# Expert weights of a mixture-of-experts block through two DMA queues instead of one

### Which function is being tuned?

```
x = x + (sigmoid(g_a) * y_a + sigmoid(g_b) * y_b) @ W_o
h = RMSNorm(x)
top_v, top_i = top_k(h @ router_w + router_b, 4);  top_w = softmax(top_v)
for each expert e, for its tokens:
    hm = h @ w1[e] + b1[e]                  # w1[e]: 1024 x 2048, 8 MiB
    gate, up = min(hm[:, :1024], 7), clip(hm[:, 1024:], -7, 7)
    y = ((up + 1) * gate * sigmoid(1.702 * gate)) @ w2[e] + b2[e]    # w2[e]: 1024 x 1024, 4 MiB
x = x + sum over the 4 experts of top_w * y
```

### What does the change do?

SyncE's queue now carries the first matrices alone, and at the end the second matrix of the last expert. The second matrices of experts 1 to 30 (but for the first half of expert 1, which was held in its own buffer before too) are issued by ScalarE into its own queue: both halves of expert e+1 right after ScalarE has waited for the end of TensorE's work with expert e's second matrix and has moved the upper half of its product out of PSUM. The last expert's second matrix goes into the buffer of the even experts' first matrix, W1B, once TensorE has used that buffer for the last time, in four transfers of 4, 2, 1 and 1 k-tiles (2, 1, 0.5 and 0.5 MiB) in place of two of 4.

```diff
--- before.py
+++ after.py
@@ -42,6 +42,7 @@
 W1_TILES, W2_TILES = 2, 4
 W1_CHUNKS, W2_CHUNKS = KT // W1_TILES, KT // W2_TILES
 SPLIT = ((0, 1), (0, 3))
+TAIL = (0, 4, 6, 7)
 WARM = 10
 SCRATCH = 256
 EPS = 1e-6
@@ -167,6 +168,7 @@
         mergedT = view(W1B, (KT - 1) * 2 * FF, KT, SEQ)
         w1b_sb = view(W1B, 0, KT, 2 * FF)
         w1_of = (w1b_sb, w1_sb)
+        w2_last = view(W1B, 0, KT, D)
 
         xT = view(HT, 0, KT, P)
         gate_sb, up_sb = HT[:, 1024:1536], HT[:, 1536:2048]
@@ -242,6 +244,7 @@
         w1_in = [[sem(f"w1{'ab'[a]}_in{i}") for i in range(W1_CHUNKS)] for a in range(2)]
         w2_in = [sem(f"w2_in{i}") for i in range(W2_CHUNKS)]
         held_in = sem("held_in")
+        tail_in = [sem(f"tail_in{i}") for i in range(len(TAIL))]
         stored = [sem(f"stored{n}") for n in range(2 * TT)]
 
         consts, consts2 = sem("consts"), sem("consts2")
@@ -327,9 +330,9 @@
 
             def load_experts(c):
 
-                def load_w1(j, a):
-
-                    for i in range(W1_CHUNKS):
+                def load_w1(j, a, chunks=range(W1_CHUNKS)):
+
+                    for i in chunks:
                         k = W1_TILES * i
 
                         sp.wait_ge(w1_used[a], (j + PAIRS * c) * KT + (k + W1_TILES))
@@ -383,23 +386,19 @@
                     sp.wait_ge(w1_used[1], KT)
                     first_w1(1, 2, 2)
                 else:
+                    sp.wait_ge(w2_used, c * (PAIRS * 2 * KT) + KT)
                     load_w1(0, 0)
                     load_w2(0, 0)
                     load_w1(0, 1)
                 load_w1(1, 0)
                 load_w1(1, 1)
-                load_w2(0, 1, range(1, W2_CHUNKS) if isinstance(c, int) else range(W2_CHUNKS))
-                load_w1(2, 0)
-                load_w2(1, 0)
-                load_w1(2, 1)
-                load_w2(1, 1)
-                load_w2(2, 0)
-                with sp.Fori(2, PAIRS - 1) as j:
-                    load_w1(j + 1, 0)
-                    load_w2(j, 1)
-                    load_w1(j + 1, 1)
-                    load_w2(j + 1, 0)
-                load_w2(PAIRS - 1, 1)
+                with sp.Fori(2, PAIRS) as j:
+                    load_w1(j, 0)
+                    load_w1(j, 1)
+                sp.wait_ge(w1_used[0], c * (PAIRS * KT) + (PAIRS + 1) * KT)
+                for k, end, landed in zip(TAIL, TAIL[1:] + (KT,), tail_in):
+                    i, at = k // W2_TILES, k % W2_TILES * D
+                    sp.dma_start(w2_last[:, k:end, :], expert_w2[EXPERTS - 1, i, :, at:at + (end - k) * D].rearrange("p (k n) -> p k n", k=end - k)).then_inc(landed, 16)
 
             load_experts(0)
             sp.wait_ge(count_ready, 1)
@@ -650,28 +649,34 @@
                 act.wait_ge(gate_ready, e + 1)
                 act.activation(sg_sb, gate_sb, ACT.Sigmoid, scale=ALPHA).then_inc(esig_ready, 1)
 
-            def expert_out(e, a):
-
+            def expert_out(j, c, a, chunks):
+
+                e = (j + PAIRS * c) * 2 + a
                 act.wait_ge(act_tr, e + 1)
                 act.activation(actT, ATP[:, :].rearrange("p (j s) -> p j s", s=P), ACT.Copy).then_inc(actT_ready, 1)
 
                 act.wait_ge(w2_used, e * KT + 2 * KT)
                 act.activation(y_sb[a * CH:(a + 1) * CH, 1, :], YP[CH:P, :], ACT.Copy).then_inc(y_high, 1)
-
-            def two_experts(j, c, last):
+                for i in chunks:
+                    k = W2_TILES * i
+                    act.dma_start(w2_sb[:, k:k + W2_TILES, :], expert_w2[ds(j * 2 + a + 1, 1), i, :, :].rearrange("a p (k n) -> p (a k) n", k=W2_TILES)).then_inc(w2_in[i], 16)
+
+            def two_experts(j, c, last, first=False):
                 pair = j + PAIRS * c
                 sigmoid(pair * 2 + 1)
-                expert_out(pair * 2, 0)
+                expert_out(j, c, 0, range(1, W2_CHUNKS) if first else () if last else range(W2_CHUNKS))
                 if not last:
                     sigmoid(pair * 2 + 2)
 
                 act.wait_ge(pickw_tr, pair + 1)
                 act.activation(comb, CTP[:, 0:SEQ].rearrange("p (t s) -> p t s", s=P), ACT.Copy).then_inc(comb_ready, 1)
-                expert_out(pair * 2 + 1, 1)
+                expert_out(j, c, 1, () if last else range(W2_CHUNKS))
 
             def experts(c):
                 sigmoid(c * EXPERTS)
-                with act.Fori(0, PAIRS - 1) as j:
+                if isinstance(c, int):
+                    two_experts(0, c, False, True)
+                with act.Fori(1 if isinstance(c, int) else 0, PAIRS - 1) as j:
                     two_experts(j, c, False)
                 two_experts(PAIRS - 1, c, True)
 
@@ -991,8 +996,9 @@
                             last = pe.matmul(dst[g * CH:(g + 1) * CH, :], xT[:, k, a * CH:(a + 1) * CH], w1_of[a][:, k, at:at + 512], start=False, stop=True, skip_group_check=True)
                     last.then_inc(w1_used[a], 1)
 
-            def expert_y(pair, a):
-
+            def expert_y(j, a, c, tail=False):
+
+                pair = j + PAIRS * c
                 e = pair * 2 + a
                 pe.wait_ge(act_ready, e + 1)
                 for q in range(4):
@@ -1006,12 +1012,14 @@
                 pe.matmul(YP[:, :], sel[a].bitcast(part32), b2_parts.bitcast(part32), start=True, stop=True)
                 pe.wait_ge(actT_ready, e + 1)
                 for k in range(KT):
-                    src = held_sb if first and a == 1 and k < W2_TILES else w2_sb
-                    if first and a == 1 and k == 0:
+                    src = w2_last if tail else held_sb if first and a == 1 and k < W2_TILES else w2_sb
+                    if tail:
+                        if k in TAIL:
+                            pe.wait_ge(tail_in[TAIL.index(k)], c * 16 + 16)
+                    elif first and a == 1 and k == 0:
                         pe.wait_ge(held_in, 16)
                     elif k % W2_TILES == 0:
-
-                        pe.wait_ge(w2_in[k // W2_TILES], e * 16 + (0 if k == 0 and not first else 16))
+                        pe.wait_ge(w2_in[k // W2_TILES], (j * 2 + a + (EXPERTS - 1) * c) * 16 + (0 if k == 0 and not first else 16))
                     g, q = divmod(k, 4)
                     for i in range(2):
                         last = pe.matmul(YP[i * CH:(i + 1) * CH, :], actT[:, q, g * CH:(g + 1) * CH], src[:, k, 512 * i:512 * i + 512], start=False, stop=True, skip_group_check=True)
@@ -1029,7 +1037,7 @@
                     gather(pair + 2)
 
                 pe.wait_ge(added, pair * 4 + 4)
-                expert_y(pair, 0)
+                expert_y(j, 0, c)
                 if not last:
 
                     pe.wait_ge(up_ready, pair * 2 + 2)
@@ -1039,7 +1047,7 @@
                 for t in range(TT):
                     ins = pe.transpose(CTP[:, t * P:(t + 1) * P], pick_w[:, t, :], ident[:, :])
                 ins.then_inc(pickw_tr, 1)
-                expert_y(pair, 1)
+                expert_y(j, 1, c, last)
 
                 pe.wait_ge(comb_ready, pair + 1)
                 pe.wait_ge(y_low, pair * 2 + 2)
```

### Where does the old version spend its time?

One profiled execution on the slowest core, in us unless ns is written; L12 is line 12 of the kernel. 1 busy time (PEld: TensorE's weight loads), 2 busy tenths in 40 slices (PEclk: granted clock), 3 DMA queues, 4 the chain that ended last, 5 costly groups with the idle time before them and its releaser, 6 DMA issues.

```text
span 1123.2 us, 12921 instructions
## 1 busy us (share of the span) xinstructions
PE 1039.6 (93%) x5144; PEld 487.1 (43%) x5144; DVE 315.1 (28%) x645; ACT 141.6 (13%) x244; POOL 16.0 (1%) x49
## 2 busy tenths in 40 slices
PE   8999999999999999999989989898989898989896
PEld 5888985443434343434333333333424242424232
DVE  5676533212121212121212121212122121312121
ACT  2266312100000000000000000000000000000000
POOL 1101000000000000000000000000000000000000
PEclk9999999999999999999999999999999999999999
DMA  8705949899969999999999999999999999999995
GB/s 331 268 30 206 334 170 401 363 425 428 428 265 405 430 428 429 427 429 428 429 428 429 428 428 428 428 428 429 428 429 428 429 428 428 428 428 428 429 428 199
DMA packets 45899, 432.24 MB, mean 385 GB/s; under 512 B 5137, under 2 KB 14386, under 8 KB 21042
## 3 DMA queue, kind: packets, MB, share of 16 engines
q1 hardware_dynamic: 45874, 431.90, 92.2%
HBM read 430.83 MB, written 1.05 MB: 385 GB/s over the span
## 4 chain that ended last, share of the span: by engine, by line
PE 56%; DMA 38%; SPq 1%; ACT 1%; DVE 1%; issue 1%; POOL 0%; ACTq 0%; DVEq 0%
DMA W<-in_expert_w 38%; PE bank L991 18%; PE bank L1017 14%; PE bank L736 8%; PE bank L955 5%; PE bank L888 2%; PE bank L1049 2%; PE bank L766 1%; ACT W1B L656 1%; SPq L336 1%; PE bank L712 1%; PE bank L777 1%; PE bank L786 1%; PE bank L865 1%; PE bank L999 1%
## 5 line engine op out<-in xcount | busy, mean ns | idle before, releaser
L1017 PE MATMUL bank<-W,W1B 128*64 128x512 f32 x1008 | 227.6, 600 | 32.4 <-ACT W1B L656 28.6
L991 PE MATMUL bank<-W1B,HT 128*64 128x512 f32 x1024 | 227.3, 595 | 20.9 <-DMA W1B<-in_expert_w 20.9
L991 PE MATMUL bank<-W,HT 128*64 128x512 f32 x1024 | 225.5, 595 | 5.0 <-DMA W<-in_expert_w 5.0
L1408 DVE TENSOR_SCALAR HT<-bank 128x512 f32<-128x512 f32 x32 | 22.1, 692 | 446.8 <-PE bank L991 446.8
L1017 PEld LDWEIGHTS bank<-W,W1B 128*64 128x64 f32 x1008 | 71.0, 137 | 171.4 <-issue 157.0
L991 PEld LDWEIGHTS bank<-W1B,HT 128*64 128x64 f32 x1024 | 72.2, 137 | 167.5 <-issue 143.2
L991 PEld LDWEIGHTS bank<-W,HT 128*64 128x64 f32 x1024 | 71.2, 137 | 151.0 <-issue 137.2
L651 ACT ACTIVATE YB<-HT 128x512 f32<-128x512 f32 x32 | 20.2, 631 | 569.0 <-DVE HT L1408 569.0
L1049 PE MATMUL bank<-OT,YB 128*128 128x512 f32 x128 | 58.7, 601 | 13.3 <-DVE OT L1427 13.3
L1427 DVE COPY OT<-bank 64x512 f32<-64x512 f32 x32 | 21.9, 683 | 171.1 <-PE bank L1017 171.1
L955 PEld LDWEIGHTS bank<-W1B,H 128*128 128x128 f32 x480 | 54.7, 192 | 12.2 <-issue 12.2
(11 more groups left out here) (211 smaller groups left out, 725.1 us busy)
## 6 DMA issues: line engine op xcount, KB each, us to landing
W<-in_expert_w SPq DMA_DIRECT2D x127, 2048.0 KB, 24.3
W1B<-in_expert_w SPq DMA_DIRECT2D x62, 2048.0 KB, 31.2
W<-in_w_in SPq DMA_DIRECT2D x8, 1024.0 KB, 11.9
W<-in_w_in SPq DMA_DIRECT2D x2, 2048.0 KB, 17.3
W1B<-in_expert_w SPq DMA_DIRECT2D x4, 1024.0 KB, 8.4
W<-in_w_o SPq DMA_DIRECT2D x2, 2048.0 KB, 12.6
W1B<-in_w_in SPq DMA_DIRECT2D x1, 2048.0 KB, 25.1
HELD_W<-in_expert_w SPq DMA_DIRECT2D x1, 2048.0 KB, 13.9
```

The lines of the kernel that those rows point to most:

```text
L991: last = pe.matmul(dst[g * CH:(g + 1) * CH, :], xT[:, k, a * CH:(a + 1) * CH], w1_of[a][:, k, at:at + 512], start=False, stop=True, skip_g ...
L1017: last = pe.matmul(YP[i * CH:(i + 1) * CH, :], actT[:, q, g * CH:(g + 1) * CH], src[:, k, 512 * i:512 * i + 512], start=False, stop=True, ...
L1408: dve.tensor_scalar(gate_sb, GATE[:, :], LIMIT, None, ALU.min).then_inc(gate_ready, 1)
```

### What were the times without the change?

| | us |
|---|---|
| median of three runs | 1126.38 |
| the profiled execution, its own time | 1125.07 |
| span of its profile | 1123.2 |
| TensorE busy with matmuls | 1039.6 (93%) |
| VectorE busy | 315.1 (28%) |
| ScalarE busy | 141.6 (13%) |
| DMA, share of the chain that ended last | 38% |
| TensorE, share of that chain | 56% |
| bytes moved, mean rate over the span | 432.24 MB, 385 GB/s |

### What happened to the run time?

Change in run time: +0.54%.

The kernel became slower: 1132.26 us (1130.06 to 1134.72, six runs) against 1125.86 us (1125.58 to 1127.73, six runs), a ratio of 1.0054 with a 95% interval from 1.0042 to 1.0067. The profiled execution of the changed kernel took 1134.01 us, its span is 1132.1 us. Line 996 is now the first matrices' matmuls (991 before), line 1025 the second matrices' (1017 before).

What follows compares the result with a forecast made beforehand. The prediction took expert weight transfers to bound the kernel from about 520 us on, with TensorE setting the end. Gains of 6 and 4.7 us, 10.7 us in all, gave 1116.0 us, range 1111.0 to 1122.0 us.

Steps and rivals of the forecast that it cites:

- What bounds the kernel is the transfers: From about 520 us on, expert weight transfers run at 428 GB/s without a gap; a pair's 25.2 MB take 58.8 us.
- The gap around 310 to 322 us: Over 300 to 360 us, 340 instead of 428 GB/s loses 12.3 us; a separate second-matrix queue brings all back.
- The last first matrix shares the rate with expert 30's second matrix: Near the end, the last first matrix comes about 6 us earlier than 1087.24 us, when its last quarter was used.
- After it TensorE needs 22 us in place of 26.7: After the last first matrix, TensorE's remaining work and hand-overs take 22 us against 26.7 us, gaining 4.7 us.
- The strongest way to a slower kernel: Alternating queues lower 428 to 418 GB/s over the remaining 780 us, costing 18.7 us; slower by over 0.2%: chance 0.07.
- the 10.7 us forecast for the change: Whole kernel: 6 us from the earlier last first matrix plus 4.7 us from TensorE's shorter work after it.

### Why was the prediction wrong?

The main cause of the slower time is that the second matrix of each odd expert, in a queue of its own, gets only about half of the transfer rate, because first matrices that TensorE does not need yet move beside it. In most pairs its second half becomes usable 21 to 23 us after its issue, and TensorE needs it some 20 us after. TensorE waited 32.2 us in all for second matrices (3.3 us before). The waits for first matrices are gone (25.9 us before), so the waits for weights took the place of one another, 32.2 us against 29.2 us, and the filled gap gained nothing. What makes the kernel slower, and not only no faster, is the clock: behind six of the new waits TensorE ran 16 matmuls wholly or in part at the lower one, 13.8 us more. Issuing just the first half of each second matrix some 3.5 us earlier, with the two queues kept, brought 1118.4 us in place of 1132.3, against 1126.5 us of the kernel before: that is the number that shows it.

Step by step:

- *What bounds the kernel is the transfers, at 428 GB/s, and a pair takes 58.8 us.* Right for the kernel before, from 542.8 us on. The changed kernel moves at the same 428 GB/s, but its pace is no longer set by the sum of the bytes. A pair is a loop: the even product ends, the odd second matrix is issued, 22.9 us later its second half is there, 3.7 us for that half, and 30.9 us of other work up to the end of the next even product. That makes about 58 us, and 60 to 61 us where the clock falls, against 55.0 us of TensorE's own.
- *The gap around 310 to 322 us is filled and all of its 12.3 us come back, since with a queue of their own the second matrices hold up nothing.* This is the step that failed. The gap was filled (428 GB/s in place of 340 over 300 to 360 us), and the last weights landed about 12 us earlier. But the earlier bytes were first matrices that TensorE was not waiting for. The kernel before ran four pairs at 55.1 us until 542.8 us, living on buffers filled ahead (25.2 MB in 55.1 us are 457 GB/s, more than the 428 that moved); the changed one ran the same four at 59.7 us. The lead was never spent: for the last 30 us or so of TensorE's work no weights moved at all. The head-of-line wait, in which first matrices stood behind a second matrix that had to wait for its buffer, was counted as pure loss; it had also kept first matrices from competing with the urgent matrix.
- *The last first matrix shares the rate with expert 30's second matrix and comes 6 us earlier.* The sharing was seen at this one place, where it costs little, and not in every pair, where it sets the loop. In the event TensorE began the last first matrix at 1090.9 us and waited for none of it, so its landing decided nothing.
- *After it TensorE needs 22 us in place of 26.7, a gain of 4.7 us.* Right in mechanism and nearly in size: with the tail put in alone the kernel took 1122.2 us against 1126.5, 4.3 us less. The kernel before had lost its time there in waits of 2.45 and 0.50 us and in 16 matmuls at the lower clock (5.35 us in place of 3.65).
- *The strongest way to a slower kernel is a lower full rate.* It did not happen: 428 GB/s before and after. The slower kernel came from how that rate is divided, a rival that the prediction did not have. With the tail left out and only the two queues put in, the kernel took 1140.1 us, 13.6 us more than before; the tail hid 7.8 us of it.

Two runs tell the sharing from the late moment of issue. With the changed tail, all weights in one queue and both halves issued as late as ScalarE does, TensorE waited 1.6 us for second matrices and the kernel took 1125.4 us; its 3.1 us over the same kernel with the earlier issue are about what the gap in the transfers grew by, 2.9 us. With ScalarE's late issue kept and only an eighth of the odd first matrices loaded (the rest left out, with the same matmuls), no wait for weights was left and the kernel took 1085.7 us. So it takes both, a late issue and bytes beside it. Holding each even first matrix back until the odd second matrix had landed did not help: 1157.1 us. The odd second matrix again took 23 to 24 us there; that the held bytes came as a burst and stood beside the next one is likely, but no run isolates it.

The Trainium skill, "DMA: Bandwidth & Descriptors", section "Queues, rings and completion order", says that each DMA engine goes round between the queues that have work for it; the 42% of the rate that the second matrix had in one such stretch agrees with that. Its section "Issuing engines are not separate DMA queues" says that issuing from several engines saves no more than the time to issue; the 428 GB/s before and after agree.

Two things stay open. The kernel with the earlier issue gained 8.1 us and not the 10.7 us forecast for the change. Of that the tail by itself gives 4.3 us, so the two queues with the earlier issue add 3.8 us (1122.2 - 1118.4) where the prediction had counted 6. It still waited 22.7 us for first matrices, with the lower clock behind four of the waits, and whether another order of the two queues would take that away was not tried. And why the clock falls behind some waits of about 3 us and not behind others was not looked into: after a wait of 3.03 us that ended at 671.75 us the 16 matmuls took 3.65 us, and after one of 2.30 us that ended at 1025.60 us they took 5.35 us.

### What carries over to other kernels?

A second queue adds no rate; it changes who gets it. Before a transfer is moved into a queue of its own, compare the time from its issue to its use with its bytes at half of the rate, in every stage and not only where the old queue had a gap. And a gap in the transfers that is filled with data not needed yet gains nothing while the engine waits for something else: ask which buffer the engine waits for at the next limit, and issue that one earliest.

### What did the runs show of the hardware?

Waits of about the same total length cost differently here: short ones spread over a pair cost nothing of the clock, single longer ones did. From the end of pair 1 to the end of pair 14 (thirteen pairs, 715 us at 55.0 us each) the kernel before lost 33.8 us (748.8 - 715) and the changed one 47.6 us (762.6 - 715), of which 13.8 us were matmuls at the lower clock; that leaves 33.8 us for the waits, as before. In the kernel before the waits were for quarters of the first matrices, several short ones in a pair, and the granted clock was 1.00 over 700 to 760 us; in the changed one they were single ones of up to 3.3 us, and behind half of them 16 matmuls took 5.35 to 6.57 us in place of 3.65, with a clock of 0.50 where a window lies within the slow stretch (378.2 to 381 us). The kernel before has one such place, in its tail: behind a wait of 2.45 us the 16 matmuls took 5.35 us.
